# Fewer semaphore waits by transitive tracking, and W3 matmuls ahead of W1, in a four-layer decoder trunk

## The edit

`finalize` now goes through all instructions in the order in which they were recorded and keeps for each engine how far it is known that every engine has come (`known`). Each instruction gets a copy of that state (`_K`). Waiting for an instruction brings in its `_K` too, and a wait for an engine's semaphore is left out where `known` covers it already. DMA waits come first; waits for engines then go from the latest recorded dependence to the earliest. In `ab_stage` the 8 matmuls with W3 are issued ahead of the 8 with W1; Silu still reads the W1 bank, and the product reads Silu's output and the W3 bank.

```diff
-        for e in self.ENGS:
-            waited = {}
-            for ins in self.q[e]:
...
-                for k, (sem, val) in need.items():
-                    if waited.get(k, 0) >= val:
-                        continue
-                    waited[k] = val
-                    ins.waits.append((sem, val))
+        allins = sorted((ins for e in self.ENGS for ins in self.q[e]), key=lambda i: i.uid)
...
+            for k, (sem, val, d) in need_d.items():
+                if waited_d[e].get(k, 0) >= val:
+                    continue
+                waited_d[e][k] = val
+                ins.waits.append((sem, val))
+                if d is not None:
+                    for ee, v in d._K.items():
+                        if known[ee] < v:
+                            known[ee] = v
+            for d in sorted(need_e.values(), key=lambda x: -x.uid):
+                if known[d.eng] >= d.semval:
+                    continue
+                ins.waits.append((self.esem[d.eng], d.semval))
+                for ee, v in d._K.items():
+                    if known[ee] < v:
+                        known[ee] = v
+                if known[d.eng] < d.semval:
+                    known[d.eng] = d.semval
+            if not ins.is_dma and ins.flag:
+                own[e] = ins.semval
+                K = dict(known)
+                if K[e] < ins.semval:
+                    K[e] = ins.semval
+                ins._K = K
+            else:
+                ins._K = dict(known)
...
                     for k in range(NCH):
-                        mm(pa[:, 0:n], W1[:, k, jj * 128:(jj + 1) * 128], hT[:, k, t0:t0 + n],
+                        mm(pbb[:, 0:n], W3[:, k, jj * 128:(jj + 1) * 128], hT[:, k, t0:t0 + n],
                            start=(k == 0), stop=(k == NCH - 1))
                     for k in range(NCH):
-                        mm(pbb[:, 0:n], W3[:, k, jj * 128:(jj + 1) * 128], hT[:, k, t0:t0 + n],
+                        mm(pa[:, 0:n], W1[:, k, jj * 128:(jj + 1) * 128], hT[:, k, t0:t0 + n],
                            start=(k == 0), stop=(k == NCH - 1))
```

More of the change, by code:

```diff
@@ L45 @@
 class Ins:
-    __slots__ = ("eng", "fn", "deps", "idx", "flag", "semval", "is_dma", "dma_sem", "dma_val", "waits", "uid", "_prev")
+    __slots__ = ("eng", "fn", "deps", "idx", "flag", "semval", "is_dma", "dma_sem", "dma_val", "waits", "uid", "_prev", "_K")
 class Prog:
@@ new lines, in finalize @@
+        bysem = {}
+        zero = {e: 0 for e in self.ENGS}
+        known_eng = {e: dict(zero) for e in self.ENGS}
+        waited_d = {e: {} for e in self.ENGS}
+        own = {e: 0 for e in self.ENGS}
+        for ins in allins:
+            e = ins.eng
+            known = known_eng[e]
+            need_e = {}
+            need_d = {}
+            for d in ins.deps:
+                if d.is_dma:
+                    k = id(d.dma_sem)
+                    if k not in need_d or need_d[k][1] < d.dma_val:
+                        need_d[k] = (d.dma_sem, d.dma_val, d)
+                else:
+                    if d.eng not in need_e or need_e[d.eng].semval < d.semval:
+                        need_e[d.eng] = d
+            if ins.is_dma and ins._prev is not None:
+                k = id(ins._prev[0])
+                if k not in need_d or need_d[k][1] < ins._prev[1]:
+                    need_d[k] = (ins._prev[0], ins._prev[1], None)
+            for k, (sem, val, d) in need_d.items():
[22 more added lines that the diff above has]
+                ins._K = K
+            else:
+                ins._K = dict(known)
```

## The program it belongs to

```python
def swiglu(h, w1, w3, w2):
    return (jax.nn.silu(h @ w1) * (h @ w3)) @ w2

# trunk, per layer i
h = rmsnorm(x, norm_mix[i])
x = x + (pool_mixer(h, ...) if i % 2 == 0 else gla_mixer(h, ...))
x = x + swiglu(rmsnorm(x, norm_ffn[i]), ffn_w1[i], ffn_w3[i], ffn_w2[i])
```

## The kernel as it stood

| | before |
|---|---|
| time, median of 3 runs | 4106.44 us (4106.36 to 4266.65) |
| time of the profiled execution | 4103.95 us |
| its span on the slowest core | 4102.4 us |
| PE (TensorE matmul) busy | 3186.0 us, 78% |
| DVE (VectorE) busy | 1906.7 us, 46% |
| ACT (ScalarE) busy | 1005.5 us, 25% |
| POOL (GpSimd) busy | 202.1 us, 5% |
| granted TensorE clock, mean of that core | 0.864 of full speed |
| chain that ended last | PE 67%, DVE 16%, issue 8%, ACT 6%, DMA 2% |

### Profiler output for the unedited kernel

One profiled execution on the slowest core, in us unless ns is written; L12 is line 12 of the kernel. 1 busy time (PEld: TensorE's weight loads), 2 busy tenths in 40 slices (PEclk: granted clock), 3 DMA queues, 4 the chain that ended last, 5 costly groups with the idle time before them and its releaser, 6 DMA issues.

```text
span 4102.4 us, 49760 instructions; the slowest of 8 cores (4095.7 to 4102.4 us)
## 1 busy us (share of the span) xinstructions
PE 3186.0 (78%) x16560; PEld 1534.3 (37%) x16560; DVE 1906.7 (46%) x3355; ACT 1005.5 (25%) x1776; POOL 202.1 (5%) x318
## 2 busy tenths in 40 slices
PE   4357999977776669999535799997776666999987
PEld 3123444424443324444212344442443332444444
DVE  4643334436555544334575333443655554433443
ACT  1122111144444421111112211113444442111122
POOL 1210000100000000000121000010000000000000
PEclk7567999978888779999757799998888877999985
DMA  3202111311133021212010211131023302221101
GB/s 106 33 4 52 31 32 24 45 21 15 50 64 74 2 57 32 31 24 43 1 22 10 53 31 31 24 45 21 9 55 64 74 2 57 32 31 24 24 27 62
DMA packets 142867, 147.24 MB, mean 36 GB/s; under 512 B 22622, under 2 KB 124030, under 8 KB 142588
## 3 DMA queue, kind: packets, MB, share of 16 engines
q0 software_dynamic: 101312, 87.14, 14.6%
q1 hardware_dynamic: 41308, 56.91, 4.3%
HBM read 203.26 MB, written 28.83 MB: 57 GB/s over the span
## 4 chain that ended last, share of the span: by engine, by line
PE 67%; DVE 16%; issue 8%; ACT 6%; DMA 2%; DVEq 0%; POOL 0%; ACTq 0%; SPq 0%; POOLq 0%
PE ps L292 67%; DVE arena L305 6%; DVE arena L315 5%; ACT arena L301 5%; DVE xT L305 3%; DVE hT L315 2%; ACT L301 1%; DMA arena<-sg_in 1%; DMA arena<-xin 1%; DVEq L219 0%; POOL arena L321 0%; DVE arena L321 0%; ACT wslot L301 0%; ACTq L219 0%; SPq L327 0%
## 5 line engine op out<-in xcount | busy, mean ns | idle before, releaser
L292 PE MATMUL ps<-hT,wslot 128*128 128x512 bf16 (+1 forms) x8320 | 1639.2, 357 | 33.8 <-DVE hT L315 27.3
L292 PEld LDWEIGHTS ps<-hT,wslot 128*128 128x128 bf16 x8320 | 765.2, 101 | 857.9 <-issue 116.0
L292 PE MATMUL ps<-arena,wslot 128*128 128x512 bf16 (+2 forms) x4416 | 890.6, 339 | 149.0 <-DVE xT L305 66.2
L301 ACT ACTIVATE arena<-ps 128x512 f32<-128x512 f32 (+4 forms) x979 | 497.0, 534 | 1944.5 <-PE ps L292 1899.0
L305 DVE TENSOR_TENSOR xT<-ps,xT 128x512 f32<-128x512 f32 (+1 forms) x1280 | 749.1, 609 | 230.6 <-PE ps L292 224.9
L305 DVE TENSOR_TENSOR arena<-arena,ps 128x512 bf16<-128x512 f32 (+1 forms) x440 | 267.3, 608 | 1061.8 <-PE ps L292 1022.0
L292 PEld LDWEIGHTS ps<-arena,wslot 128*128 128x128 bf16 x4416 | 344.6, 98 | 655.9 <-issue 422.1
L292 PE MATMUL ps<-arena 128*128 128x128 bf16 (+2 forms) x840 | 128.7, 268 | 240.0 <-DVE arena L305 156.4
L301 ACT ACTIVATE arena<-xT 128x512 bf16<-128x512 f32 (+1 forms) x360 | 187.4, 559 | 360.4 <-PE ps L292 342.9
L292 PE MATMUL ps<-hT,arena 128*128 128x512 bf16 (+1 forms) x160 | 62.0, 541 | 259.8 <-DVE hT L315 189.1
L292 PE MATMUL ps<-cst,arena 128*128 128x128 f32 (+1 forms) x912 | 200.9, 379 | 72.5 <-DVE arena L315 45.8
(11 more groups left out here) (41 smaller groups left out, 949.2 us busy)
## 6 DMA issues: line engine op xcount, KB each, us to landing
wslot<-ffn_w POOLq DMA_DIRECT2D x48, 1024.0 KB, 11.2
wslot<-ffn_w POOLq DMA_DIRECT2D x24, 768.0 KB, 8.5
arena<-sg_in SPq DMA_DIRECT2D x32, 512.0 KB
ngs<-arena SPq DMA_DIRECT2D x32, 512.0 KB
arena<-xin SPq DMA_DIRECT2D x17, 512.0 KB
y<-arena SPq DMA_DIRECT2D x17, 512.0 KB
wslot<-gla_w_in POOLq DMA_DIRECT2D x16, 512.0 KB, 9.2
wslot<-gla_w_in POOLq DMA_DIRECT2D x16, 256.0 KB, 5.6
```

The costliest lines, as they stand in the source:

```text
L292: return P.add("pe", lambda e: e.matmul(out, lhsT, rhs, start=start, stop=stop), reads=[lhsT, rhs], writes=[out])
L301: return P.add("act", lambda e: e.activation(out, in_, func, bias=bias, scale=scale), reads=reads, writes=[out])
```

## Expected

In the FFN the matmuls on PE were taken to set the pace, other engines mattering only where they return a PSUM bank late. 4106 + 27 - 17 - 30 = about 4086 us, range 4040 to 4125.

## Timing with the edit

The edit cost 1.3% of the run time.

The change makes the kernel slower: 4159.1 us, median of 5 runs (4158.69 to 4162.75), against 4106.4 us; the ratio is 1.0132, with a 95% interval of 1.0117 to 1.0147. In the profiled executions the span of the slowest core goes from 4102.4 to 4157.2 us.

The account below looks back on a forecast made before the run.

Parts of the forecast that it names:

- each late product delays the third y group by 0.35 to 0.4 us, 72 times, +27 us: FFN y stages after full 512-column tiles: Silu after W3 holds back product and first y add; 72 delays, about +27 us.
- each y add waits for PE and for VectorE's own older write, and that the second wait goes, -17 us: FFN y adds: PE's count covers VectorE's older xT write; dropping that wait closes most 0.08 us breaks, -17 us.
- 400 to 600 pruned waits on the path outside the FFN, -30 us: Gated attention and pooling layers: an estimated 400 to 600 pruned waits lie on the chain between engines, -30 us.
- The rival in the prediction: Few pruned waits on the chain outside the FFN, Silu delays every y stage 0.6 us: 4132 us; no separate chance.

## Review

### Why the prediction was wrong

The prediction was 4086 us, 0.5% faster, in a range of 4040 to 4125: 27 us lost by the new order of the matmuls, 47 gained by fewer waits. The kernel took 4159 us. By the spans of the profiled executions both terms failed by nearly the same: the order cost 64 us, and the fewer waits gained 9.

Some words for what follows. The FFN's width is taken in groups of four or three chunks of 128. For a chunk and a tile of columns, 8 matmuls with W1 and 8 with W3 fill two PSUM banks, Silu (ScalarE) reads the first, and the product (VectorE) multiplies its result with the second; all chunks of a group make an ab stage. A y stage then multiplies the products by W2, eight output chunks in turn through two banks, and VectorE adds each to `xT` (a y add), which frees its bank.

**The main cause of the loss.** It is the order of W1 and W3. W3's result is needed only by the product, W1's by Silu and then by the product; with W1 last, Silu (0.60 us) no longer runs under W3's matmuls but behind them. With the order of before put back and the pruned waits kept, the ratio to the kernel before is 0.9968; with the new order and the old waits it is 1.0181. By spans, the order costs 64 us with pruned waits (4093.4 against 4157.2) and 83 us with the old ones. It matters mostly in the last chunk of a stage: with W1 first in that chunk alone, and W3 first in all others, the span is 4104.9 us, which gives back 52 of the 64.

**The forecast that each late product delays the third y group by 0.35 to 0.4 us, 72 times, +27 us.** The mechanism was right and the size nearly so for groups of four chunks: the product started 0.96 us after the y matmuls (0.85 had been forecast) and the third y group 2.39 us after them (2.35 forecast, 1.97 before). PE's pause went from 0.08 to 0.51 us; four layers of four groups with three such tiles make 48, 20.6 us. In the groups of three chunks, where the y adds already set the pace of the y stage, the delay is not partly absorbed: 0.94 us against 0.30 with pruning alone, 24 times, 15.4 us. So this term is 36 us, not 27; summed over all 72 places of the two traces it is 36.2.

**Terms left out of the cost of the order.** The prediction looked only at y stages. Where an ab stage of three chunks is followed by another ab stage, the last chunk of the first and the first chunk of the second use the same banks. In the old order Silu had freed W1's bank long before; in the new one the first matmul needs W3's bank, which only the product frees, 1.63 us of pause. It happens eight times, 13 us, and with the banks taken by a running counter instead the span fell by 13.6 us. The 128-column tile, whose chunks are too short to hide Silu and the product, adds 0.18 us to a stage (3.92 for 3.74, 3.02 for 2.84) and more next to a mixer, about 6 us of PE's idle time over its 24 stages. And four times, in layers 0 and 2, a norm follows an ab stage directly and its first matmul waits 1.36 us for ScalarE, where it had no pause with the order put back: 5.4 us. Together with the y pauses this is about 61 of the 64 us; the last two terms were read from the traces and not tested by a run of their own.

One more cost of the order turned out small. W1's weights are loaded ahead of W3's, so with W3 first the first FFN matmul of layer 0 waits for the later of the two loads, 6.86 us instead of 2.42 and, for W3, another 1.59. By the fourth chunk of that stage the two kernels are 1.0 us apart.

**The forecast that each y add waits for PE and for VectorE's own older write, and that the second wait goes, -17 us.** This was wrong in its premise. In the program the y adds wait for one semaphore, TensorE's, before and after the change; VectorE had already waited for its own older count. I had read the 0.17 us ahead of an add as two waits. It stands there with one wait as well, and the 0.08 us pauses stayed. The cost of a wait was not the error: with every wait issued twice the loop through one bank, of which those pauses are a part, grew from 1.97 to 2.14 us.

**The forecast of 400 to 600 pruned waits on the path outside the FFN, -30 us.** Too many. Pruning alone took 2,040 waits away and gained 9 us of span, 13 by the ratio; at the 0.06 us that I had given a wait that would be about 150 (an estimate). The two attention stretches were as long with pruning alone as before it (440.2 and 441.3 against 440.0 and 440.5 us), and the two waits ahead of a state update on VectorE that I had taken as the model are still there after the change. Where such a wait did go, at another update of that stretch, the step from the event to the instruction went from 0.17 to 0.10 us. In the FFN, where Silu and the product had room under the next matmuls, taking waits from both gained nothing. So a satisfied wait was worth about 0.06 us on the path, behind the event that matters, and nothing that could be seen elsewhere. The new list does little about the first kind: it issues the waits of an instruction from the latest recorded dependence to the earliest. Counted in the two programs, about 1,600 waits stood ahead of the one for the latest recorded dependence and 1,400 behind it; with pruning alone it is about 270 and 1,070 (rounded, as the order of the old list is not fixed by the program). How much that order matters was not tested.

In the reordered kernel the pruning did more, 28 us (4185.3 against 4157.2), since there Silu and the product had come onto the path with up to three waits each: pauses of 0.63, 1.75 and 1.13 us became 0.51, 1.63 and 0.94. The pauses of these three kinds make about 9 of the 28, summed over the two traces; the rest was not separated, and only two executions stand behind the kernel with the old waits.

**The rival in the prediction**, 4132 us by a full 0.6 us at each y stage and little pruning gain, pointed the right way; it too lacked the pauses outside the y stages and kept the -17. I gave 0.02 to slower by over 2% and 0.92 to within 2%, which the 1.3% fits; the range did not, and neither did the direction.

The Trainium skill, Perfetto Trace Analysis, section Optimization Strategy, says to take the gaps on the busiest engine and find for each which instruction updates the semaphore that it waits for. The missing 13 us could not be found so: in the kernel before there is no gap in that place, 96 matmuls pass in 20.88 us from 747.29 on. For a change of order the same question has to be asked of every handover, from y stage to y stage, from ab stage to ab stage and from ab stage to norm, also where PE does not pause yet.

### What to carry to other kernels

Where two matmul groups feed a two-step elementwise tail, issue first the one whose result goes through the longer tail, so that its first step runs under the other group; check the last group of each stage and each reuse of a bank across a stage's border, since there the tail is not covered. A bank index that begins anew in each stage can put the same bank on both sides of the border; here a running counter gave back 13.6 us. Price a removed wait by its place and not by its number: read whether it stands behind the event that ends the idle time of an engine on the path, and look in the program, not in a gap's length, for how many waits an instruction really has.

### What the runs showed of the hardware

Satisfied waits are dearer on the path than I had thought: with every wait issued twice, 10,956 more of them added 271 us, 6.6%. A second wait ahead of y matmuls took the step from an add on VectorE to the next matmul from 0.14 to 0.24 us, so about 0.1 us on PE; on VectorE a second one ahead of an add makes 0.08 (0.09 to 0.17).

The Trainium skill, VectorE: DVE Perf Modes, section The DRAIN you can't avoid, tells of eight copies in a row that took the same time with a semaphore after each as with one at the end. No run here repeats that. It tells of one engine's instructions in a row, and can't be read as a rule for handovers between engines, where this case shows the cost above.
